# Turning the key pages between projection chunks, the value pages between convolution steps, and the rows last

## The diff under test

Key pages are turned into a buffer of their own between chunks 6 to 13 of the projection, into PSUM banks 4 to 7, which the chunks leave alone. Value pages take the places that the key pages had in PG: a sequence's value pages are loaded, all by SyncE, when its key pages have been turned. They are turned into the old KT8, into banks 0 to 3, each sequence followed by a step of the key convolution. The prompt's blocks are copied during the projection and convolved right behind it; the rows are turned behind the value pages. The position table is loaded and turned at the beginning of the projection. Loops over chunks and page loads are written out where the new work stands in them.

```diff
+            pe.wait_ge(pos_in, 16)
+            nc.tensor.transpose(ps[:, 7, 0:LP], POSN[0:LP, :], IDN[0:LP, 0:LP]).then_inc(pos_t, 1)
...
+            for it in range(3, 7):
+                for j in range(2):
+                    chunk(it, j)
+                    if it == 3 and j == 1:
+                        pe.wait_ge(pos_read, 2)
+                    turn_pages(pe, 0, 2 * it - 6 + j)
             pe.wait_ge(slot_free[0], SL0[a][0] + 8)
             product(pe, CH0[a] + 14, CH0[a] % 2, 0, 0, KT, UH, UL, True, True)
-            pe.wait_ge(win_done, 15)
-            turn_pages(pe, 0)
-            nat_pe(pe, 0, 10)
-
+            pe.wait_ge(phi_full, 32)
             pe.wait_ge(kt_a, 10)
             pe.wait_ge(kt_d, 10)
+            prompt_conv(pe, 0)
+            prompt_conv(pe, 1)
+            pe.wait_ge(win_done, 15)
             for t in range(4):
                 mm = nc.tensor.transpose(ps[:, 0, t * 32:t * 32 + 24], QT[0:24, MG, t * P:(t + 1) * P], IDN[0:24, 0:24])
             mm.then_inc(gn_t, 1)
+            conv_pe(pe, 0, 0, 2)
             pe.wait_ge(spn_in, 16)
             for g in range(4):
                 mm = nc.tensor.transpose(ps[:, 1, g * 120:g * 120 + 120], SPN[0:120, g * P:(g + 1) * P], IDN[0:120, 0:120])
             mm.then_inc(spn_t, 1)
-            pe.wait_ge(nat_a, NA_KV)
-            pe.wait_ge(nat_d, ND_KV)
-            pe.wait_ge(pos_in, 16)
-            nc.tensor.transpose(ps[:, 7, 0:LP], POSN[0:LP, :], IDN[0:LP, 0:LP]).then_inc(pos_t, 1)
+            conv_pe(pe, 0, 2, 4)
             pe.wait_ge(gn_ready, 1)
             pe.wait_ge(exs_ready, 1)
-            pe.wait_ge(phi_full, 32)
-            conv_pe(pe, 0)
-            prompt_conv(pe, 0)
-            turn_pages(pe, 1, 0, 2)
-            prompt_conv(pe, 1)
-            turn_pages(pe, 1, 2, NB)
+            for b in range(NB):
+                turn_pages(pe, 1, b)
+                conv_pe(pe, 0, *CONV_STEPS[b])
+            pe.wait_ge(kt_a, 18)
+            pe.wait_ge(kt_d, 18)
+            nat_pe(pe, 0, 6)
             pe.wait_ge(phi2_full, 64)
             pe.wait_ge(hg_ready, 1)
...
-            pe.wait_ge(kt_a, 18)
-            pe.wait_ge(kt_d, 18)
-            nat_pe(pe, 10, 12)
+            nat_pe(pe, 6, 10)
+            pe.wait_ge(nat_a, NA_KV)
+            pe.wait_ge(nat_d, ND_KV)
             pe.wait_ge(kc_ready, 1)
...
-            conv_pe(pe, 1)
+            nat_pe(pe, 10, 12)
+            conv_pe(pe, 1, 0, LP)
```

ScalarE and VectorE take their copies into the projection, and ScalarE's row copies stand behind the gelu of the keys:

```diff
+            for m in range(14):
                 if m:
                     hi(act, *split_args(a, m + 1))
...
+                evac(m, m % 2, QSC if 4 <= m < 8 else 1.0, CH0[a] + m)
+                if m >= 6:
+                    compress_evac(act, 0, 0, m - 6, m - 5)
...
-            compress_evac(act, 0, 0)
-            nat_act(act, 0, 10)
...
+            compress_evac(act, 1, 0, 0, NB)
             compress_gelu(act, 0)
-            compress_evac(act, 1, 0)
-            nat_act(act, 10, 12)
+            nat_act(act, 0, 12)
...
+                if j == 9:
+                    dve.wait_ge(slot_free[0], SL0[a][0] + 6)
+                    prompt_blocks(dve, 0)
+                if j >= 6:
+                    compress_evac(dve, 0, 1, j - 6, j - 5)
             dve.wait_ge(win_done, 15)
-            compress_evac(dve, 0, 1)
-            nat_dve(dve, 0, 10)
...
+            compress_evac(dve, 1, 1, 4, NB)
+            nat_dve(dve, 0, 6)
```

The loads (SyncE) and the new buffers:

```diff
+            def value_pages(b):
+                ids = page_ids(sp, b)
+                sp.wait_ge(kt_t, b + 1)
+                for p in range(NPG):
+                    page_load(sp, 1, b, p, vpg_full[b], ids[p])
...
+        KT8 = [v.rearrange("p (g b l j) -> p g b l j", g=NG, b=NB, l=8) for v in (AR1[:, 15 * T:15 * T + NB * PAST], v2["KT8"])]
...
+        CONV_STEPS = ((4, 6), (6, 8), (8, 10), (10, 12), (12, 13), (13, 14), (14, 15), (15, 16))
...
+        PG = AR1[:, 15 * T + NB * PAST:15 * T + 2 * NB * PAST].rearrange("p (s j n) -> p s j n", s=NB, j=NPG // 2)
...
-        SPN = T2[:, 1, 0:512]
+        SPN = RAW[:, 1, 0:512]
...
+        def turn_pages(pe, kv, b):
+            n = 8 * kv + b
+            pe.wait_ge((kpg_full, vpg_full)[kv][b], 16 * NPG)
+            pe.wait_ge(kt_a, n + 1)
+            pe.wait_ge(kt_d, n + 1)
+            for q in range(2):
+                for j in range(4):
+                    mm = nc.tensor.transpose(ps[:, turn_bank(kv, b, q), j * P:(j + 1) * P], PG[:, b, j, q * P:(q + 1) * P], IDN[:, :])
+            mm.then_inc(kt_t, 1)
...
+        def turn_bank(kv, b, q):
+            return 4 * (1 - kv) + 2 * (b % 2) + q
```

More of the change, by code:

```diff
@@ L1264, in build @@
               ("QB", 512), ("WPL", 512), ("PX", 1584), ("gap", 16),
-              ("K1", 4096), ("PTC", 1024), ("PCX", 1024), ("X2", 2048), ("GR", 16), ("GN", 96)]
+              ("K1", 4096), ("PTC", 1024), ("PCX", 1024), ("X2", 2048), ("GR", 16), ("GN", 96), ("POSN", P)]
         v1 = carve(AR1, AR1N, S1)
@@ L1294, in attn_sp, with columns @@
             n0 = CH0[a]
-            def columns(it, at, j, c0, c1, b):
+            def columns(it, at, j, c0, c1):
                 load_chunk(sp, it * 2 + (n0 + at + j), (n0 + j) % 2, win_parts((n0 + j) % 2, ds(c0, 64), ds(c1, 64)))
[L1298 to L1302, removed]
+            def value_pages(b):
[3 more added lines that the diff above has]
+                    page_load(sp, 1, b, p, vpg_full[b], ids[p])
             sp.wait_ge(ix_in, 16)
@@ L1312, in attn_sp @@
                             sp.dma_start(SCALE2_SRC[k].unsqueeze(1), ada_rows(FFN_UNITS, k).unsqueeze(1)).then_inc(apre_full[1], 16)
-                        ids = page_ids(sp, 2)
-                        for p in range(NPG):
-                            page_load(sp, 1, 2, p, vpg_sp, ids[p])
+                        sp.dma_start(POSN[0:LP, :], cmp_pos[0].rearrange("(l q) d -> l (q d)", q=2)).then_inc(pos_in, 16)
                     else:
-                        columns(it, 0, j, c, c + 64, it + 2)
+                        columns(it, 0, j, c, c + 64)
             sp.wait_ge(ada_mm, ADA_MM0 + 8 * (FFN_UNITS + 1))
@@ L1323, in attn_sp @@
                     c = (it * 2 + j) * 64 + 512
[L1324 to L1329, removed]
+                    columns(it, 4, j, c, c + 256)
+            for it in range(3):
+                for j in range(2):
+                    c = (it * 2 + j) * P + 1024
+                    columns(it, 8, j, c, c + 64)
+                    if it:
+                        value_pages(2 * it - 2 + j)
             wv = w_in[0].rearrange("(k p) n -> p k n", p=P)
@@ L1334, in attn_sp @@
                                            for q in range(2)])
+            for b in range(4, NB):
+                value_pages(b)
             n0 = CH0["w_out"]
@@ L1349, in attn_sp @@
                 sp.dma_start(GS[:, h:h + 4, :], bass.AP(BTD.tensor, 1 + h * BTW, [[1, P], [BTW, 4], [1, 512]])).then_inc(gs_in, 16)
-            sp.dma_start(POSN[0:LP, :], cmp_pos[0].rearrange("(l q) d -> l (q d)", q=2)).then_inc(pos_in, 16)
             sp.dma_start(SPN[0:NB * PST, :], state_pool[0].rearrange("b t n -> (b t) n")).then_inc(spn_in, 16)
@@ L1361, in attn_sp @@
                                      bass.AP(GD.tensor, c * NB * 64 + b * 64, [[1, 64], [128, 4], [1, 1]])).then_inc(gr_in, 16)
-            sp.wait_ge(pconv, 2)
+            sp.wait_ge(conv_done, 1)
             sp.dma_start(WPL[:, :, :], w_pool[0].rearrange("g p n -> p g n")).then_inc(wpl_in, 16)
@@ L1417, in attn_pool @@
             pool.wait_ge(chunk_mm, 2 + CH0["w_in"])
[L1418 to L1422, removed]
+            for b in range(NB):
+                ids = page_ids(pool, b)
+                for j in range(NPG):
+                    page_load(pool, 0, b, j, kpg_full[b], ids[j])
             pool.wait_ge(win_done, 15)
-            pool.wait_ge(kt_t, 8)
             nc.gpsimd.memset(v2["W2K"][:, :], 0.0)
[L1426 to L1429, removed]
+            nc.gpsimd.memset(v2["W2V"][:, :], 0.0).then_inc(phi_zero, 1)
             for c in range(3):
@@ L1432, in attn_pool @@
                                QT[NH * c:NH * c + NH, MG, TP:T].rearrange("h (b i) -> h b i", b=NB)).then_inc(gd_out, 16)
+            pool.wait_ge(conv_done, 1)
+            nc.gpsimd.memset(KCP[:, :], 0.0)
+            nc.gpsimd.memset(VCP[:, :], 0.0).then_inc(kcp_zero, 1)
+            nc.gpsimd.memset(v1["QB"][:, :], 0.0)
             pool.drain()
@@ L1512, in nat_bank @@
         def nat_bank(k):
-            return 4 + k % 4 if k < 10 else k % 4
+            return k % 4
         def nat_pe(pe, k0, k1):
@@ L1545, in attn_pe, with chunk @@
             unit_add(pe, FFN_UNITS, 5, RS[:, 0:2 * P], 0)
-            with pe.Fori(1, 7) as it:
-                for j in range(2):
-                    pe.wait_ge(slot_free[j], SL0[a][j] + 1 + it)
-                    product(pe, it * 2 + (CH0[a] + j), (CH0[a] + j) % 2, j, 0, KT, UH, UL, True, True)
+            pe.wait_ge(pos_in, 16)
```

(128 more changed lines are left out.)

## The computation

```python
u = modulate(x, 1)
u_pool, q, k_c, v_c, k_s, v_s, k_w, v_w, g_raw = jnp.split(u @ p['w_in'], splits, axis=-1)
...
kc_full = jnp.concatenate([kc_past, k_c], axis=1)
vc_full = jnp.concatenate([vc_past, v_c], axis=1)
kc_cmp = compress(kc_full, p['w_phi_k1'], p['w_phi_k2'], p['cmp_pos'])
vc_cmp = compress(vc_full, p['w_phi_v1'], p['w_phi_v2'], p['cmp_pos'])
...
def compress(k_full, w1, w2, cmp_pos):   # blocks of 32 rows with stride 16
    lhs = k_full.transpose(0, 2, 1, 3).reshape(B * G, T, dk)
    w_blk = w1.reshape(L_CMP, HEAD_DIM, HEAD_DIM)
    h = lax.conv_general_dilated(lhs, w_blk, (STRIDE,), 'VALID', dimension_numbers=('NWC', 'WIO', 'NWC'))
    h = h + jnp.einsum('ld,ldh->h', cmp_pos, w_blk)
    h = jax.nn.gelu(h) @ w2
```

## Where the time went without the edit

| | |
|---|---|
| median of 3 runs | 1335.95 us (1335.0 to 1336.01) |
| profiled execution | 1333.0 us, span 1331.3 us |
| TensorE (PE) busy | 1277.3 us, 96% of the span |
| VectorE (DVE) busy | 568.7 us, 43% |
| ScalarE (ACT) busy | 439.7 us, 33% |
| GpSimd (POOL) busy | 188.7 us, 14% |
| chain that ended last | PE 87%, DVE 6%, ACT 4%, DMA 1% |
| convolution matmuls (L2430) in that chain | 2% |
| granted TensorE clock, mean | 0.988 of full speed |

### Its profile

One profiled execution on the slowest core, in us unless ns is written; L12 is line 12 of the kernel. 1 busy time (PEld: TensorE's weight loads), 2 busy tenths in 40 slices (PEclk: granted clock), 3 DMA queues, 4 the chain that ended last, 5 costly groups with the idle time before them and its releaser, 6 DMA issues.

```text
span 1331.3 us, 25202 instructions
## 1 busy us (share of the span) xinstructions
PE 1277.3 (96%) x9736; PEld 1150.0 (86%) x9736; DVE 568.7 (43%) x969; ACT 439.7 (33%) x680; POOL 188.7 (14%) x372
## 2 busy tenths in 40 slices
PE   5999999999999999998989999999999999999997
PEld 3899999999999998996656677979999999988875
DVE  2532222322333366115677776673332332332466
ACT  3322222222211135225466554253222222233343
POOL 3000000000000026552380160141000000030000
PEclk9999999999999999999999999979999999999999
DMA  9545454454342237763640074412223223363463
GB/s 296 161 125 160 127 177 139 136 177 127 110 161 87 81 104 159 183 133 100 217 122 2 26 223 126 152 33 81 79 80 93 79 79 88 90 197 131 150 195 129
DMA packets 217370, 170.15 MB, mean 128 GB/s; under 512 B 47049, under 2 KB 198905, under 8 KB 217226
## 3 DMA queue, kind: packets, MB, share of 16 engines
q1 hardware_dynamic: 210657, 151.37, 39.1%
q0 software_dynamic: 6640, 17.82, 4.7%
HBM read 164.75 MB, written 8.63 MB: 130 GB/s over the span
## 4 chain that ended last, share of the span: by engine, by line
PE 87%; DVE 6%; ACT 4%; issue 1%; DVEq 1%; DMA 1%; SPq 0%; ACTq 0%
PE ps L301 61%; PE ps L891 10%; PE ps L276 3%; PE ps L2430 2%; ACT AR L1827 2%; PE ps L1124 1%; PE ps L1725 1%; DVE AR L2463 1%; PE ps L1616 1%; DVE AR L1991 1%; PE ps L2629 1%; PE ps L1633 1%; PE ps L1175 1%; DMA AR<-in_x_sample_dram 1%; DVE WL L259 1%
## 5 line engine op out<-in xcount | busy, mean ns | idle before, releaser
L301 PE MATMUL ps<-UH,WH 128*128 128x288 f32 x1680 | 362.3, 296 | 4.4 <-DVE WL L259 2.4
L301 PE MATMUL ps<-UH,WL 128*128 128x288 f32 x1680 | 357.6, 294 | 0.0
L301 PE MATMUL ps<-UL,WH 128*128 128x288 f32 x1680 | 357.6, 294 | 0.0
L259 DVE TENSOR_TENSOR WL<-RAW,WH 128x1024 fp32r<-128x1024 f32 x136 | 167.6, 1233 | 334.0 <-ACT WH L255 330.4
L301 PEld LDWEIGHTS ps<-UH,WH 128*128 128x128 f32 x1680 | 268.1, 188 | 11.1 <-issue 6.2
L301 PEld LDWEIGHTS ps<-UL,WH 128*128 128x128 f32 x1680 | 270.0, 188 | 0.0
L301 PEld LDWEIGHTS ps<-UH,WL 128*128 128x128 f32 x1680 | 268.5, 188 | 0.0
L255 ACT ACTIVATE WH<-RAW 128x1024 fp32r<-128x1024 f32 x136 | 143.0, 1052 | 147.1 <-PE ps L301 134.8
L891 PE MATMUL ps<-WH,H 128*128 128x512 f32 x380 | 97.3, 398 | 0.0
L659 DVE TENSOR_TENSOR T<-MU,ps 128x576 f32<-128x576 f32 x44 | 33.2, 754 | 144.6 <-PE ps L301 143.4
L494 POOL TENSOR_TENSOR AR<-AR 128x576 f32<-128x576 f32 x12 | 19.8, 1647 | 519.0 <-ACT AR L411 456.3
(11 more groups left out here) (364 smaller groups left out, 1464.1 us busy)
## 6 DMA issues: line engine op xcount, KB each, us to landing
RAW<-in_w_ffn_in_dram SPq DMA_DIRECT2D x88, 512.0 KB, 4.0
AW<-in_w_ada_dram SPq DMA_DIRECT2D x42, 512.0 KB, 4.4
RAW<-in_w_ffn_out_dram SPq DMA_DIRECT2D x36, 512.0 KB, 3.5
AR<-in_w_ada_dram SPq DMA_DIRECT2D x7, 1024.0 KB, 11.5
RAW<-in_w_ffn_out_dram SPq DMA_DIRECT2D x16, 448.0 KB, 3.8
AR<-in_w_ada_dram SPq DMA_DIRECT2D x14, 512.0 KB, 6.0
RAW<-in_w_in_dram SPq DMA_DIRECT2D x28, 256.0 KB, 4.0
AW<-in_w_ffn_out_dram SPq DMA_DIRECT2D x14, 512.0 KB, 3.5
```

What stands on the lines that cost most here:

```text
L259: nc.vector.tensor_tensor(WL[:, slot, :], RAW[:, slot, :], WH[:, slot, :].bitcast(F32), ALU.subtract).then_inc(split_done, 1)
L301: mm = nc.tensor.matmul(ps[:, 2 * uslot + h, 0:HT], W[:, wslot, k * P:(k + 1) * P], R[:, k0 + k, h * HT:(h + 1) * HT], start=(first and k ...
```

## A guess before measuring

TensorE, busy for 96% of the span, was taken to bound the kernel. A gain of 8.6 us, less 2.7 us for the pool state and 2.3 us for the rows, left 3.6 us: 1332 us, from 1327.5 to 1336.

## Measured

The kernel now needs 2.0% more time.

The changed kernel takes 1362.12 us (median, 1359.8 to 1364.67) against 1335.47 us: a ratio of 1.0199, with a 95% interval of 1.0183 to 1.0215. It is 2% slower, 26.7 us. The profiled execution took 1359.8 us, its span is 1358.2 us, against 1333.0 and 1331.3 us before. TensorE's busy time hardly rose, from 1277.3 to 1281.1 us, so the loss is idle time of TensorE.

A forecast was written before the change was run, and what follows sets the result against it.

The forecast's parts named there:

- the one on the pool state: After the projection: pool state lands 8.0 us after its request, about 6 us of work covers it, TensorE waits some 2.7 us.
- The prediction's warning: Strongest way to a slower kernel: later pool state and row stores holding up pooling lose 7 us more, ending at 1339 us.
- Page turns between chunks and between convolution steps: Key and value page transposes should wait for nothing; before, pace losses were some 3.6 us (keys) and 2.4 us (values).
- The gain forecast in the stage: From last projection chunk to value convolution: about 8.6 us of TensorE's gaps can be had, before new waits.
- 2.3 us for the rows: Row transposes stand behind the last value page and the gelu with its table load on ScalarE: about 2.3 us more.
- the way to the other side: Pool state lands later still; row stores, issued some 15 us later on GpSimd, hold up pooling: 7 us more, 1339 us.

## Afterwards

### Why the prediction was wrong

**The main cause: SyncE's issue time, counted at nothing.** In the changed kernel TensorE stands still for 24.7 us because the load of the pool state was issued at 636.0 us, 21 us after the projection had ended. SyncE was busy from 604.9 to 634.8 us with the 32 loads of the last four sequences' value pages, which stand ahead of the bias loads and the pool state in its program. When GpSimd issued these 32 loads and SyncE asked for the pool state before the projection ended, the kernel took 1334.37 us instead of 1362.12 us; the kernel before took 1335.24 us beside it. With only the pool state moved ahead it took 1343.06 us, because the bias loads were still stuck behind the pages and TensorE then waited 8.3 us through VectorE. With only the pages moved to GpSimd it took 1345.7 us, with 6.2 us of wait left. So it was not bandwidth: the same bytes issued by GpSimd cut the wait to a quarter, and with the pool state asked for early as well no load was waited for.

**The step that failed** is the one on the pool state: that it "is still asked for only when the projection is over, and lands 8.0 us later", with 2.7 us of wait; TensorE waited 24.7 us. The landing was near (9.7 us). The false part is that SyncE is free to ask when the projection ends: the sum has no term for its issuing. In the kernel before it was free, its last page issued by 574 us. The change lets a sequence's value pages be loaded only when its key pages have been turned, and gives SyncE all 64 of these loads instead of 48; the first is issued at 565.7 us where it was 496.8 us. A group of eight takes 7 to 8 us there: 32 in 29.87 us, the reading of the page numbers between the groups included. The changed program and the trace of before held most of this: that trace shows groups of eight loads at 5.3 to 5.9 us each, and in the program the loop over the last four sequences stands right ahead of the bias loads and the pool state. 32 loads times 0.7 us, the 5.5 us of a group divided by eight, come to an estimate of 22 us of issuing ahead of the pool state. The prediction's warning of a pool state that "lands later still" priced this and late row stores together at 7 us more, and named the landing, not the issuing.

On this the Trainium skill (DMA: Bandwidth & Descriptors, section "Issuing engines are not separate DMA queues") says that issuing from several engines saves only sequencer time, "which is usually small relative to the DMA itself". This case is the exception: issuing took 29.87 us for 32 loads that landed in 2.1 us (the median of one), and the sequencer time was the loss.

**What was right, and its size.** Page turns between chunks and between convolution steps waited for nothing. The gain forecast in the stage was 8.6 us less 2.3 us for the rows, 6.3 us, had the pool state cost nothing. With no load waited for, the stage was 4.8 us shorter than before (131.2 against 136.0 us). The waits at the rows were 2.25 us, as forecast, so the gross gain was about 7.0 us and not 8.6 us. That agrees with the trace of before, in which all waits of TensorE in this stage sum to 6.9 us: its page turns waited 4.3 us in total, where the prediction, by the interval between their starts and an estimate of their work, counted 6.0 us.

**What was missing.** Even with the last page loads on GpSimd and the pool state asked for early the kernel ends where it ended before, at 1334.37 us (ratio 0.9987, 0.9975 to 0.9999). In the profiled executions the gain is lost again in the prompt's softmax, from the value convolution to the last scores: 101.1 us there against 96.1 us before. The rows are stored later, so the pooling on GpSimd starts later (677.7 against 658.8 us) and lies over another part of VectorE's softmax; TensorE falls to 0.58 of 2 us in places, and its granted clock to half from about 699 to 709 us. The prediction named late row stores holding up the pooling, but only as the way to the other side and in one sum with the pool state.

How the pooling acts shows best in an execution whose clock stayed at 1.00 there (the two small row stores of the pooling issued ahead of GpSimd's large state copies, the pooling still 25.9 us behind the start of the value convolution). The stretch took 99.8 us, 3.7 us more than before, and 3.6 us of these are longer waits of TensorE for VectorE's scaling of the softmax, whose instructions of 128x384 took 735 ns while GpSimd pooled and 415 ns behind it. What that costs the kernel is not settled: with the state copies moved behind the pooling it began 11.6 us behind the start of the value convolution and the stretch took 98.1 us, but the times did not part clearly (1334.95 and 1332.54 us, ratios 0.999 and 0.9987 to the kernel before, with intervals of 0.12 to 0.15% to either side).

The granted clock has a part in it as well. Of 17 executions measured beside it, the kernel before took 1333.02 to 1334.30 us in three at a mean clock of 0.988, that of its profile, and 1334.64 to 1337.00 us in eleven at 0.983. The kernel with the pages on GpSimd and the early pool state took 1329.90 us in its one execution at 0.987, 1332.03 us in one at 0.983, and 1334.10 to 1335.06 us in five at 0.980, a clock that the kernel before showed in none of the 17. At a like clock it is thus some 3 to 5 us faster, by few executions, which is near the gain of the stage; in half of its ten executions the gain goes along with a lower clock. Why the clock is lower there is open.

**The rest of the 26.9 us between the two profiled spans.** The changed kernel was 3.4 us late before its first changed work on TensorE, at a lower granted clock (0.76 against 0.90 from 500 to 520 us). This came and went without an edit there: the same mark lay at 520.0 us in the profile of one experiment and at 522.5 to 523.9 us in those of four others. The bookkeeping is 3.4 us there, 21.8 us from there to the value convolution, 4.0 us in the softmax, and 2.3 us won back later, together 26.9 us.

### What to carry to other kernels

An engine that issues loads is a resource with a busy time of its own: add up its issues (here 0.6 to 0.8 us for a load of 64 KB with a page number from a register, 7 to 8 us for a group of eight with the reading of its page numbers) between the moment that frees it and the load that is waited for. When a change ties loads to a later event, look at what stands behind them in that engine's program, and put a load that the bounding engine will wait for ahead of them or on another engine. A gain of a few microseconds in one stage can be lost in the next: here it went with a later start of the pooling and with a lower granted clock.

### What the runs showed of the hardware

- Pending copies held up GpSimd's own computing: with three state copies (two of 2 MB) issued just before, the pooling began 16.7 us after the last issue, near the landing of these copies (14.4 to 16.4 us), although the two stores that it needs had landed within 3.6 us; with the copies moved behind it, it began 4.0 us after the last issue. The program has a drain at this place; that the drain is the reason is argued, not shown.
- While GpSimd pooled, VectorE's scaling instructions of 128x384 took 735 and 768 ns, and 415 and 416 ns once the pooling was over, in two of the kernels; 676 and 416 ns in the kernel before.
- The 240 KB of the pool state landed in 3.3 to 4.2 us in the four kernels that asked for it ahead of the two bias loads of 1 MB, and in 8.0 to 10.5 us in the three that asked for it behind them.
- After idle times of TensorE of 24.7, 8.3 and 6.2 us the granted clock was at 0.50 when work resumed, and the next instructions ran long: a convolution step of eight products took 3.29 and 3.63 us for 1.91 us, and a page turn 1.94 us for 1.09 us.
